# One decoder trunk on one core: GpSimd's arithmetic moved, masks as matmuls, query tiles in reverse

## The chip, the core and the metric

The kernel runs on one core of a Trainium2 chip. The metric is the device time of one execution in microseconds, as the median of several runs. The core's engines are called as the profile calls them: PE (TensorE; PEld are its weight loads), DVE (VectorE), ACT (ScalarE), POOL (GpSimd) and SP (SyncE, which issues most of the weight loads).

## The reference

Two decoder layers on 512 tokens of width 1024, all in float32. Each layer has three residual parts. The first mixes tokens with three groups of heads that share one input projection:

```python
h = rmsnorm(x, norm_mix[l])
proj = h @ w_in[l]
ya = diff_attention(aq, ak, av, lam, subln_a[l], lam_init)
yb = rmsnorm(stick_breaking(bq, bk, bv), norm_b_out[l])
yc = rmsnorm(chunk_spatial_gating(gelu(cu), gelu(cv), ...), norm_c_out[l])
x = x + concatenate([ya, yb, yc]) @ w_out[l]
```

Group A (4 heads, two causal softmax maps of dimension 64 per head, value dimension 128) gives `softmax(s0) - lam * softmax(s1)` times the values. Group B (4 heads of dimension 64) is strictly causal: with scores z, `w = exp(log_sigmoid(z) + after)`, where `after` is the sum of `log_sigmoid(-z)` over the later keys before the query, and w is 0 unless the key is before the query. Group C multiplies inside chunks of 128 tokens. Then follow a cross attention to 256 memory tokens and a mixture of 16 experts (two per token).

## The kernel before, in words

Tokens lie in four tiles of 128 partitions. Each engine runs a list of its own that is written out by hand; semaphores (`wait_ge`) tie the lists together. Nothing reorders them, so a wait stops all that stands behind it on that engine.

One layer runs through these stages:

1. *Products.* The input projection in six pieces (`ORDER`). Weights are split into a high and a low part (ACT copies to the high part in `split_high`, DVE subtracts in `split_low`), so that each product is three matmuls in a faster format. In the last three pieces PE counts product turns u = 0 to 23, and group B's four heads run between them: `b_scores` at u % 6 = 0, `b_suffix` at 3, `b_values` at 5. ACT and DVE make exp and log of the scores in between. POOL multiplies the diagonal blocks by a 0/1 mask twice per head (`masked`, lines 557 and 559), and PE waits for it (`b_sp`, `b_wm`).
2. *Turning.* 32 PE transposes in eight groups (`TURNED`, line 1678) bring A's queries and keys to `aT`; ACT and DVE copy them out alternately.
3. *Attention steps* i = 0 to 18 (`a_step` on PE, DVE and ACT), one for each query tile and head. Step i makes the scores of unit i (two maps; the causal mask is added by a matmul of an identity with `causal_b`), the transposes of unit i-2 and the value product of unit i-3. DVE takes the maxima of the scores (line 1247) and combines the two maps (lines 1255 to 1258), ACT takes the exponentials (line 810) and copies the transposes out. Units go from the first query tile (128 keys) to the last (512 keys).
4. *Output projection*, spread over steps 10 to 26. `mix_turn` turns half of a tile of the concatenated groups (line 1721), ACT and DVE split it (`mix_high`, line 847; `mix_low`), and `out_part` multiplies it with the split output weights, 12 matmuls for each of four parts of a tile. Before, features are dealt out with a stride of 8, so that each half holds features of all three groups, and the first part comes a step after the turn.
5. Cross attention, router, experts. Their lists are the same but for the order of tiles.

POOL's arithmetic between stages 1 and 4 is: the masks; the low part of the output weights (`out_low`, line 570, four pieces of 128x2048); and the scaling of B's and C's outputs into `xn` (lines 577, 581, 583).

Of the kernel before, what the change touches and what calls it, by code (L numbers as in the profile page):

```python
# [31 lines left out]
P = 128  # L32
D, S, DEPTH, M = 1024, 512, 2, 256
T, C, MT = S // P, D // P, M // P
H = 4
# [49 lines left out]
STEPS = T * H + 13  # L85
# [3 lines left out]
TURNED = ((0, 5), (4, 0), (1, 1), (5, 2), (2, 4), (6, 5), (3, 0), (7, 1))  # L89
# [30 lines left out]
def trunk(nc, x, mem, positions, norm_mix, w_in, lam_q1, lam_k1, lam_q2, lam_k2, subln_a,  # L120
# [4 lines left out]
    with ctx:  # L125
# [27 lines left out]
        strict = sb("strict", [P, P])  # L153
# [54 lines left out]
        bo = cut(ring[3], 0, T, 256)  # L208
# [3 lines left out]
        cuv = cut(work, 9216, T, 512)  # L212
# [5 lines left out]
        pa0 = [cut(work, 512 * n, 512) for n in range(3)]  # L218
        pa1 = [cut(work, 512 * n, 512) for n in (3, 4)]
        pT = cut(work, 2560, 2, 512)  # L220
        sq = cut(work, 3584, 512)
# [35 lines left out]
        def out_half(n, half):  # L257

            return ring_r[SPLIT_SLOTS[n]][:, half * HB:(half + 1) * HB]

# [37 lines left out]
        w_lo_dve, w_lo_pool = signal("w_lo_dve", 12), signal("w_lo_pool", 4)  # L298
# [3 lines left out]
        g_sq, g_ss, g_seed, g_out = (signal(n, k) for n, k in (("g_sq", 3), ("g_ss", 3), ("g_seed", 7), ("g_out", 7)))  # L302
# [5 lines left out]
        b_z, b_min, b_ln, b_sp = signal("b_z", 3 * H), signal("b_min", 3 * H), signal("b_ln", 3 * H), signal("b_sp", H)  # L308
        b_sfx, b_w, b_wm, b_pv, b_out = signal("b_sfx", 3 * H), signal("b_w", 3 * H), signal("b_wm", H + 2), signal("b_pv", H), signal("b_out", H)
# [55 lines left out]
        def w_lo(l, q):  # L365

            return w_lo_pool(l, q - 11) if q >= 12 else w_lo_dve(l, q + 1)
# [36 lines left out]
        def _(sp):  # L404
# [30 lines left out]
            for l in range(DEPTH):  # L435
# [64 lines left out]
        def _(pool):  # L500
# [4 lines left out]
            for m, v in ((ident, 0.0), (ident_b, 0.0), (causal_b, 0.0), (strict, 1.0), (strict_b, 1.0),  # L505
# [11 lines left out]
            select(strict, ALU.is_gt, 0.0, 0, -1, 1)  # L517
# [25 lines left out]
            for l in range(DEPTH):  # L543
# [1465 lines left out]
```

## Time and profile before

| | us |
|---|---|
| median of 3 runs | 1490.66 |
| lowest, highest | 1487.14, 1494.45 |
| the profiled execution's own time | 1492.01 |
| its span, first to last instruction | 1490.4 |
| PE busy in the span | 1308.6 (88%) |
| DVE, ACT, POOL busy | 978.9, 797.4, 164.5 |
| mean granted PE clock | 0.914 of full |

A busy PE is not a PE at its peak: matmuls are pipelined, and the clock that it is granted has two levels, shown as 1.00 (2.4 GHz) and 0.50 (1.2 GHz). Idle time of an engine matters only where another waits for it, so the stages are read one by one.

### The profile page before, as it was taken

The numbers are of one execution on the slowest core, as the hardware profiler recorded it, in microseconds if no ns is written. First come the engines' busy times: TensorE is split into PE (matmuls) and PEld (weight loads), VectorE is DVE, ScalarE is ACT, GpSimd is POOL, SyncE is SP. The second block draws the span as 40 slices with busy tenths as digits, with TensorE's granted clock in tenths as the row PEclk, the third lists the DMA queues.
The fourth block names the chain that finished last, engine by engine and source line by source line (L and its number), as shares of the span: only waits on it lengthen the run. The fifth ranks groups of instructions, "written<-read, shape, count | busy, mean of one in ns | idle before, by whom it ended". The sixth has DMA issues, their size and how long they took to land.

```text
span 1490.4 us, 17522 instructions
## 1 busy us (share of the span) xinstructions
PE 1308.6 (88%) x6228; PEld 1047.7 (70%) x6228; DVE 978.9 (66%) x1332; ACT 797.4 (54%) x1141; POOL 164.5 (11%) x143
## 2 busy tenths in 40 slices
PE   4999996999879999999849999689993899999980
PEld 3787773578667888888638877457863688888870
DVE  3544258654567888888574434775456788888865
ACT  3344434444425888887543433344342588878852
POOL 1000125000000000000050001500001100000002
PEclk9999995799979999999969999669995899999995
DMA  8131021015057999999542201300333699999925
GB/s 282 55 113 57 1 99 71 1 71 242 22 190 263 403 413 412 412 415 400 211 139 94 77 1 57 113 0 1 156 142 141 226 404 412 410 414 412 395 107 191
DMA packets 53136, 298.99 MB, mean 201 GB/s; under 512 B 8880, under 2 KB 11984, under 8 KB 39504
## 3 DMA queue, kind: packets, MB, share of 16 engines
q1 hardware_dynamic: 32192, 243.28, 41.4%
q0 software_dynamic: 9232, 33.98, 6.1%
q10 hardware_dynamic: 11648, 20.91, 3.7%
q8 instruction: 37, 0.61, 0.2%
q14 instruction: 27, 0.22, 0.0%
HBM read 274.03 MB, written 24.12 MB: 200 GB/s over the span
## 4 chain that ended last, share of the span: by engine, by line
PE 80%; DVE 11%; ACT 3%; issue 2%; DMA 1%; POOL 1%; ACTq 1%; POOLq 0%; DVEq 0%
PE bank L1512 71%; PE bank L1605 2%; PE bank L1878 2%; DVE ring_r L1018 2%; DVE st L1018 1%; PE bank L1594 1%; DVE work L1015 1%; PE bank L1931 1%; DVE X L1497 1%; PE bank L1525 1%; POOL work L539 1%; PE bank L1700 1%; DVE work L1258 1%; DVE X L1018 1%; DVE split_r L1047 1%
## 5 line engine op out<-in xcount | busy, mean ns | idle before, releaser
L1512 PE MATMUL bank<-ring_r,split_r 128*128 128x512 f32 (+1 forms) x2112 | 607.8, 387 | 9.7 <-DVE split_r L1018 6.1
L1512 PE MATMUL bank<-split_r 128*128 128x512 f32 x1536 | 497.9, 399 | 12.8 <-DVE split_r L1018 12.8
L1018 DVE TENSOR_TENSOR ring_r<-ring,split_r 128x2048 fp32r<-128x2048 f32 x192 | 433.8, 2287 | 58.0 <-ACT split_r L921 57.7
L1512 PEld LDWEIGHTS bank<-ring_r,split_r 128*128 128x128 f32 x2112 | 385.0, 191 | 87.8 <-DVE split_r L1018 6.9
L921 ACT ACTIVATE split_r<-ring 128x2048 fp32r<-128x2048 f32 x192 | 366.5, 1917 | 108.5 <-PE bank L1512 86.0
L1512 PEld LDWEIGHTS bank<-split_r 128*128 128x128 f32 x1536 | 292.2, 190 | 74.8 <-DVE split_r L1018 14.4
L1018 DVE TENSOR_TENSOR ring_r<-ring,ring_r 128x2048 fp32r<-128x2048 f32 (+1 forms) x24 | 50.7, 2114 | 128.0 <-ACT ring_r L719 127.9
L1018 DVE TENSOR_TENSOR split_r<-bank,split_r 128x512 fp32r<-128x512 f32 x112 | 74.6, 686 | 55.2 <-ACT split_r L847 33.2
L605 POOL DMA_INDIRECT work<-xn_dram,lists x32 | 54.0, 1688 | 473.9 <-PE bank L1878 428.9
L810 ACT ACTIVATE work<-bank,st 128x128 f32<-128x128 f32 (+3 forms) x64 | 33.7, 527 | 85.3 <-DVE st L1247 69.9
L1512 PE MATMUL bank<-ring 64*128 64x128 f32 (+3 forms) x128 | 71.8, 653 | 5.0 <-ACT work L810 3.0
L719 ACT ACTIVATE ring_r<-ring 128x2048 fp32r<-128x2048 f32 (+1 forms) x24 | 42.5, 1772 | 49.2 <-PE bank L1512 33.5
L1525 PE MATMUL bank<-ident,xn 128*128 128x128 f32 x192 | 29.0, 301 | 33.3 <-DVE xn L1015 25.4
L656 ACT ACTIVATE xn<-X 128x1024 f32<-128x1024 f32 x28 | 29.7, 1059 | 52.7 <-DVE X L1497 35.7
L1878 PE MATMUL bank<-ident,work 128*128 128x128 f32 x256 | 41.1, 285 | 16.7 <-DVE split_r L1018 10.5
L1525 PEld LDWEIGHTS bank<-ident,xn 128*128 128x128 f32 x192 | 26.4, 195 | 37.5 <-DVE xn L1015 26.3
L557 POOL TENSOR_TENSOR ring<-ring,strict 128x384 f32<-128x384 f32 x16 | 16.4, 1022 | 330.1 <-DVE ring L1018 268.5
L1878 PEld LDWEIGHTS bank<-ident,work 128*128 128x128 f32 x256 | 36.2, 195 | 21.9 <-DVE split_r L1018 13.1
L926 ACT ACTIVATE split_r<-bank 128x512 fp32r<-128x512 f32 x64 | 37.6, 588 | 25.6 <-PE bank L1878 25.6
L1247 DVE TENSOR_REDUCE st<-bank 128x1 f32<-128x128 f32 (+3 forms) x64 | 31.4, 491 | 23.4 <-PE bank L1512 22.2
L1512 PE MATMUL bank<-split_r,ring_r 128*128 128x512 f32 x192 | 45.9, 399 | 0.0
L962 ACT ACTIVATE work<-bank 128x512 f32<-128x512 f32 x64 | 34.5, 584 | 19.4 <-PE bank L1512 19.4
(221 smaller groups left out, 1458.7 us busy)
## 6 DMA issues: line engine op xcount, KB each, us to landing
ring<-in_w_gate SPq DMA_DIRECT2D x32, 2048.0 KB, 10.1
ring<-in_w_up SPq DMA_DIRECT2D x32, 2048.0 KB, 9.5
ring<-in_w_down SPq DMA_DIRECT2D x32, 2048.0 KB, 10.1
ring<-in_w_in SPq DMA_DIRECT2D x10, 2048.0 KB, 8.1
y_dram<-work ACTq DMA_DIRECT2D x32, 512.0 KB, 10.2
ring<-in_w_out SPq DMA_DIRECT2D x4, 2048.0 KB, 8.6
xn_dram<-xn POOLq DMA_DIRECT2D x2, 2048.0 KB, 8.0
X<-in_x SPq DMA_DIRECT2D x4, 512.0 KB, 7.7
```

The source lines that it names most:

```text
L605: pool.indirect_dma_start(out=xg[:, e % 2, :], out_offset=None, in_=xn_dram[:, :], in_offset=bass.IndirectOffsetOnAxis(ap=lists[:, e:e + 1 ...
L719: done(act, nc.scalar.activation(split_half(half, n)[0], piece_half(p, half, n), ACT.Copy), w_hi)
L810: done(act, nc.scalar.activation(o[:, 0:n], bank[A_BANK[(2 * i + m) % 3]][:, 0:n], ACT.Exp, bias=stat(MAXA + 2 * i + m), accum_out=stat(SU ...
L921: nc.scalar.activation(hi, w, ACT.Copy).then_inc(e_hi.sem, 1)
L926: nc.scalar.activation(xgT_r[:, a % 2, 0, 512 * half:512 * half + 512], bank[6][:, :], ACT.Copy).then_inc(xg_hi.sem, 1)
L962: nc.scalar.activation(yo[:, s, 512 * n:512 * n + 512], bank[4 + n][:, :], ACT.Copy).then_inc(y_out.sem, 1)
L1018: return nc.vector.tensor_tensor(o, a, b, op)
L1247: done(dve, nc.vector.reduce_max(stat(MAXA + 2 * i + m), bank[A_BANK[(2 * i + m) % 3]][:, 0:n], AX.X, negate=True), a_max)
L1512: return nc.tensor.matmul(o, w, v, start=first, stop=last)
L1525: ins = nc.tensor.transpose(bank[banks[half]][:, c * P:(c + 1) * P], xn[:, t, 4 * half + c::C], ident[:, :])
L1605: ins = nc.tensor.matmul(bank[bk][:, o + (k2 - kb) * P:o + (k2 - kb) * P + n], (neg_tri if k2 == kb else neg_one)[:, :], sp_buf[:, B_AT[k2 ...
L1878: ins = nc.tensor.transpose(bank[6][:, q * P:(q + 1) * P], xg[:, slot, 4 * half + q::C], ident[:, :])
```

## The change

- POOL's list keeps no arithmetic in the layers. B's masks become matmuls: `b_scores` adds `ident_b` times `later_b` (0 where the key is before the query, -1e30 elsewhere) to the diagonal block of each of a head's four score products. PE then waits for DVE (`b_max`) and ACT (`b_w`) directly.
- DVE takes the low parts of the output weights (`split_low` for pieces 12 to 15, at product turns 20 and 22 and steps 4 and 5) and the scaling of C (at turn 2) and B (at step 3), in place.
- A's query tiles, and with them all tiles up to the experts, run from the last to the first (`tile_at`).
- The output projection multiplies the half from B and C first, from step 8 on (`mix_turn` at steps 7 + 4t and 9 + 4t), and its weights are loaded as chunks of 128 successive features.
- Four of the eight turning groups move into the product turns 20 to 23; buffers move (A's maps to `hT`, the split mix to the old place of the maps, B's output to `cuv`).

Cut to its core:

```diff
--- before.py
+++ after.py
...
-STEPS = T * H + 13
+STEPS = T * H + 10
...
-TURNED = ((0, 5), (4, 0), (1, 1), (5, 2), (2, 4), (6, 5), (3, 0), (7, 1))
+TURNED = ((0, 5), (4, 5), (1, 5), (5, 5), (2, 5), (6, 6), (3, 7), (7, 4))
...
-        strict = sb("strict", [P, P])
+        later_b = sb("later_b", [P, P], BF16)
...
-        bo = cut(ring[3], 0, T, 256)
+        cuv = cut(work, 9216, T, 512)
+        bo = cuv[:, :, 256:512]
...
+        pa0 = [cut(h_flat, 512 * n, 512) for n in range(3)]
+        pa1 = [cut(h_flat, 512 * n, 512) for n in (3, 4)]
+        pT = cut(h_flat, 2560, 2, 512)
+        sq = cut(h_flat, 3584, 512)
...
-        mixT_r = [split_r[:, C * S + a:C * S + a + 2 * C * P].rearrange("p (w c s) -> p w c s", w=2, c=C) for a in (4096, 9216)]
+        mixT_r = [split_r[:, C * S + a:C * S + a + 2 * C * P].rearrange("p (w c s) -> p w c s", w=2, c=C) for a in (0, 2048)]
...
+        def tile_at(q):
+
+            return T - 1 - q
...
-                    load(f + W_OUT + n, wide(f + W_OUT + n, 512), columns(w_out[l], 512 * n, 512))
+                    load(f + W_OUT + n, wide(f + W_OUT + n, 512), w_out[l][:, 512 * n:512 * n + 512].rearrange("(c p) n -> p c n", c=C))
                 sp.wait_ge(*rotated(l, T))
-                sp.wait_ge(*b_wm(l, H + 1))
+                sp.wait_ge(*g_out(l, 3))
...
-            select(strict, ALU.is_gt, 0.0, 0, -1, 1)
+            select(later_b, ALU.is_gt, NEG, 0, -1, 1)
...
-                def masked(buf, sig):
-
-                    d = buf[:, 0:1536].rearrange("p (n s) -> p n s", n=3)[:, :, 0:P]
-                    done(pool, nc.gpsimd.tensor_tensor(d, d, strict[:, None, :].broadcast_to([P, 3, P]), ALU.mult), pool_step)
-                    d = buf[:, B_AT[3]:B_AT[3] + P]
-                    done(pool, nc.gpsimd.tensor_tensor(d, d, strict[:, :], ALU.mult), sig)
-
-                for n in range(H):
-                    pool.wait_ge(*b_max(l, n + 1))
-                    masked(ring[2][:, 0:1536], b_sp)
-                    pool.wait_ge(*b_w(l, 3 * n + 3))
-                    masked(ring[2][:, 1280:2816], b_wm)
-
-                def out_low(q):
-                    p, half, w = split_piece(l, q)
-                    pool.wait_ge(*w_hi(l, q + 1))
-                    done(pool, nc.gpsimd.tensor_tensor(ring_r[slot(p)][:, half * HB:(half + 1) * HB], ring[slot(p)][:, half * HB:(half + 1) * HB],
-                                                       out_half(q // 2 - 6, half).bitcast(F32), ALU.subtract), w_lo_pool)
-
-                out_low(12)
-                pool.wait_ge(*g_out(l, 3))
-                pool.wait_ge(*a_tr(l, 8))
-                b4, yb = (v.rearrange("p t (g d) -> p t g d", g=G) for v in (bo, xn[:, :, 512:768]))
-                done(pool, nc.gpsimd.tensor_tensor(yb, b4, stat(240, 16).rearrange("p (t g) -> p t g", t=T)[:, :, :, None]
-                                                   .broadcast_to([P, T, G, 64]), ALU.mult), b_wm)
-                a, n = ROWS["b_out"]
-                yb = xn[:, :, 512:768]
-                done(pool, nc.gpsimd.tensor_tensor(yb, yb, rows[:, None, a:a + n].broadcast_to([P, T, n]), ALU.mult), pool_step)
-                a, n = ROWS["c_out"]
-                done(pool, nc.gpsimd.tensor_tensor(xn[:, :, 768:1024], cuv[:, :, 0:256], rows[:, None, a:a + n].broadcast_to([P, T, n]),
-                                                   ALU.mult), b_wm)
-                for q in (13, 14, 15):
-                    out_low(q)
-
-                pool.wait_ge(*g_out(l, 7))
+                pool.wait_ge(*g_out(l, 8))
...
+                    if u in (20, 22):
+                        turned_queries(u - 20)
+                turned_queries(4)
+                turned_queries(6)
...
-                        r = i - 4 * t - 10
-                        if r in (0, 1):
-                            act.wait_ge(*mix_tp(l, 2 * t + r + 1))
+                        r = i - 4 * t - 7
+                        if r in (0, 2):
+                            act.wait_ge(*mix_tp(l, 2 * t + r // 2 + 1))
                             if t >= 2 and r == 0:
                                 act.wait_ge(*o_mm(l, 2 * t - 2))
-                            done(act, nc.scalar.activation(mixT_r[t % 2][:, 0, 4 * r:4 * r + 4, :],
+                            c = 4 - 2 * r
...
+                if q >= 12:
+                    r = slice(half * HB, (half + 1) * HB)
+                    done(dve, tt(ring_r[slot(p)][:, r], ring[slot(p)][:, r], out_half(q // 2 - 6, half).bitcast(F32), ALU.subtract), w_low)
+                    return
+                done(dve, tt(lo, piece_half(p, half, n), hi.bitcast(F32), ALU.subtract), w_low)
...
-                    if r == 4 and s < 5:
+                    if r == 4:
                         split_low(l, 2 * s + 2)
+                    if u == 22:
+                        split_low(l, 13)
...
+                        step(tt(c4, c4, stat(SEED, 16).rearrange("p (t g) -> p t g", t=T)[:, :, :, None]
+                                .broadcast_to([P, T, G, 64])))
+                        done(dve, tt(cuv[:, :, 0:256], cuv[:, :, 0:256], row("c_out")[:, None, :].broadcast_to([P, T, 256])), g_out)
...
+                    if u in (21, 23):
+                        turned_keys(u - 20)
+                turned_keys(5)
+                turned_keys(7)
...
+                        n = P * (tile_at(i // H) + 1)
...
+                        b4 = bo.rearrange("p t (g d) -> p t g d", g=G)
+                        step(tt(b4, b4, stat(240, 16).rearrange("p (t g) -> p t g", t=T)[:, :, :, None].broadcast_to([P, T, G, 64])))
+                        done(dve, tt(bo, bo, row("b_out")[:, None, :].broadcast_to([P, T, 256])), g_out)
+                    if i in (4, 5):
+                        split_low(l, 10 + i)
...
-                        r = i - 4 * t - 11
-                        if r in (0, 1):
-                            dve.wait_ge(*mixT_hi(l, 2 * t + r + 1))
-                            done(dve, tt(mixT_r[t % 2][:, 1, 4 * r:4 * r + 4, :], bank[3][:, :].rearrange("p (c s) -> p c s", c=4),
-                                         mixT_r[t % 2][:, 0, 4 * r:4 * r + 4, :].bitcast(F32), ALU.subtract), mixT_lo)
+                        r = i - 4 * t - 8
+                        if r in (0, 2):
+                            dve.wait_ge(*mixT_hi(l, 2 * t + r // 2 + 1))
+                            c = slice(4 - 2 * r, 8 - 2 * r)
+                            done(dve, tt(mixT_r[t % 2][:, 1, c, :], bank[3][:, :].rearrange("p (c s) -> p c s", c=4),
+                                         mixT_r[t % 2][:, 0, c, :].bitcast(F32), ALU.subtract), mixT_lo)
...
+                        ins = nc.tensor.matmul(bank[bk][:, o:o + P], ident_b[:, :], later_b[:, :], start=False, stop=False,
+                                               skip_group_check=True)
...
-                    pe.wait_ge(*b_sp(l, h + 1))
+                    pe.wait_ge(*b_max(l, h + 1))
...
-                    pe.wait_ge(*b_wm(l, h + 1))
+                    pe.wait_ge(*b_w(l, 3 * h + 3))
...
+                def turn(n):
+                    cc, b = TURNED[n]
+                    if n == 0:
+                        pe.wait_ge(*rotated(l, T))
+                        pe.wait_ge(*proj_act(l, 20))
+                    elif n < 4:
+                        pe.wait_ge(*(aT_dve(l, n // 2) if n % 2 == 0 else aT_act(l, n // 2 + 1)))
+                    elif n == 4:
+                        pe.wait_ge(*aT_dve(l, 2))
+                    elif n == 7:
+                        pe.wait_ge(*proj_dve(l, 8))
+                    for t in range(T):
+                        ins = nc.tensor.transpose(bank[b][:, t * P:(t + 1) * P], xn[:, t, cc * P:(cc + 1) * P], ident[:, :])
+                    ins.then_inc(a_tr.sem, 1)
...
+                                if u >= 20:
+                                    turn(u - 20)
+
+                for n in range(4, 8):
+                    turn(n)
...
-                        t, h = i // H, i % H
+                        t, h = tile_at(i // H), i % H
                         n = P * (t + 1)
+                        if i < H:
+                            pe.wait_ge(*aT_act(l, i + 1))
+                            pe.wait_ge(*aT_dve(l, i + 1))
                         for m in range(2):
                             job = 2 * i + m
+                            if job < 3:
+                                pe.wait_ge(*proj_dve(l, 8))
...
+                    q = tile_at(t)
                     if t or r:
                         pe.wait_ge(*mixT_lo(l, 2 * t + r))
-                    if r == 0:
-                        pe.wait_ge(*g_out(l, 4 + t))
-                        pe.wait_ge(*b_wm(l, H + 2))
+                    else:
+                        pe.wait_ge(*b_out(l, H))
+                        pe.wait_ge(*g_out(l, 4))
+                    if r:
+                        pe.wait_ge(*g_out(l, 5 + t))
                     for c in range(4):
-                        ins = nc.tensor.transpose(bank[3][:, c * P:(c + 1) * P], xn[:, t, 4 * r + c::C], ident[:, :])
+                        src = xn[:, q, c * P:(c + 1) * P] if r else bo[:, q, c * P:(c + 1) * P] if c < 2 else cuv[:, q, (c - 2) * P:(c - 1) * P]
...
-                    pe.wait_ge(*mixT_lo(l, 2 * t + half + 1))
-                    pe.wait_ge(*w_lo(l, 12 + 2 * n + half))
-                    if half == 0 and t:
+                    pe.wait_ge(*mixT_lo(l, 2 * t + 2 - half))
+                    if t == 0:
+                        pe.wait_ge(*w_lo(l, 15))
+                    if half and t:
...
-                        r = i - 4 * t - 10
-                        if 1 <= r <= 4:
-                            out_part(t, (r - 1) % 2, (r - 1) // 2)
+                        r = i - 4 * t - 8
+                        if 0 <= r <= 3:
+                            out_part(t, r % 2, 1 - r // 2)
                     for t in range(T):
-                        r = i - 4 * t - 10
-                        if r in (0, 1):
-                            mix_turn(t, r)
-                    if i in (24, 25):
-                        cross_norm(i - 24)
+                        r = i - 4 * t - 7
+                        if r in (0, 2):
+                            mix_turn(t, r // 2)
+                    if i in (20, 22):
+                        cross_norm(i // 2 - 10)
...
```

## Rows read from the trace of the kernel before

**Rows 1.** Windows by stage: us, then busy us (instructions) of PE, PEld, DVE, ACT, POOL, clock

```profile
118.00:214.00 96.00, 96.00 (x443) 75.11 (x444) 40.29 (x65) 36.58 (x52) 13.83 (x17) 1.00 0.13 45
...
214.00:256.00 42.00, 26.82 (x119) 17.70 (x117) 33.72 (x52) 16.34 (x42) 22.71 (x7) 0.63 0.28 100
```

**Rows 2.** Timeline, turning transposes of both layers: start, us, engine, line, shapes

```profile
217.32 3.66 PE L1678 MATMUL bank<-ident,xn 128*128 128x128 f32 x32
...
936.97 3.66 PE L1678 MATMUL bank<-ident,xn 128*128 128x128 f32 x32
```

**Rows 3.** Chain that ended last: start, us, what; scores of B, third cross tile

```profile
117.98 2.35 PE bank L1594 x8
...
349.86 0.88 PE bank L1525 x8
...
1066.64 0.88 PE bank L1525 x8
```

**Rows 4.** Timeline, DVE and POOL in the first attention steps

```profile
233.93 2.08 DVE L1018 TENSOR_TENSOR st<-st 128x1 f32<-128x1 f32 x1
...
236.04 2.45 DVE L1015 TENSOR_SCALAR work<-work,st 128x128 f32<-128x128 f32 x1
...
238.49 13.65 POOL L570 TENSOR_TENSOR ring_r<-ring,ring_r 128x2048 fp32r<-128x2048 f32 x3
...
238.53 4.60 DVE L1258 SCALAR_TENSOR_TENSOR work<-work,st 128x128 f32<-128x128 f32 x1
...
244.28 3.30 DVE L1018 TENSOR_TENSOR st<-st 128x1 f32<-128x1 f32 x1
...
247.62 4.67 DVE L1015 TENSOR_SCALAR work<-work,st 128x256 f32<-128x256 f32 x1
```

**Rows 5.** Windows of 2 us, columns as in rows 1

```profile
224.00:226.00 2.00, 1.15 (x6) 0.82 (x6) 1.54 (x7) 1.90 (x6) 0.00 (x0) 0.79 0.46 178
...
254.00:256.00 2.00, 2.00 (x5) 1.01 (x5) 1.86 (x5) 0.93 (x3) 0.00 (x0) 0.50 0.00 0
...
280.00:282.00 2.00, 2.00 (x10) 1.60 (x10) 0.00 (x0) 1.41 (x8) 0.00 (x0) 1.00 0.00 0
```

**Rows 6.** Timeline, PE at the lower clock: scores of 384 columns

```profile
257.93 1.65 PE L1512 MATMUL bank<-ring 64*128 64x384 f32 x2
...
259.72 1.65 PE L1512 MATMUL bank<-ring 64*128 64x384 f32 x2
```

**Rows 7.** Timeline, PE at the upper clock: scores, transposes, value product, output product

```profile
221.88 0.46 PE L1512 MATMUL bank<-ring 64*128 64x128 f32 x2 [0.90 <-ACT ring L800]
...
222.43 0.49 PE L1512 MATMUL bank<-ring 64*128 64x128 f32 x2
...
282.69 1.12 PE L1512 MATMUL bank<-ring 64*128 64x512 f32 x2
...
285.03 0.50 PE L1700 MATMUL bank<-ident,work 128*128 128x128 f32 x3
...
285.95 2.99 PE L1512 MATMUL bank<-ring_r,split_r 128*128 128x512 f32 x12
...
304.58 1.06 PE L1512 MATMUL bank<-work 128*128 128x128 f32 x8
```

**Rows 8.** DVE by line and shape, 100 to 260: busy us, mean ns, idle before

```profile
L1018 DVE TENSOR_TENSOR ring_r<-ring,ring_r 128x2048 fp32r<-128x2048 f32 x6 | 13.8, 2292 | 45.2 <-ACT ring_r L719 45.2
...
L1018 DVE TENSOR_TENSOR work<-work,st 128x1024 f32<-128x1024 f32 x1 | 1.2, 1224 | 0.0
```

**Rows 9.** Timeline, DVE's maximum and combine of 512 columns

```profile
291.48 0.69 DVE L1247 TENSOR_REDUCE st<-bank 128x1 f32<-128x512 f32 x1 [0.52 <-PE bank L1512]
...
298.38 0.17 DVE L1255 RECIPROCAL st<-st 128x2 f32<-128x2 f32 x1
...
299.30 0.75 DVE L1258 SCALAR_TENSOR_TENSOR work<-work,st 128x512 f32<-128x512 f32 x1
```

**Rows 10.** Timeline, a wait in the tail of the output projection

```profile
336.32 3.05 PE L1512 MATMUL bank<-ring_r,split_r 128*128 128x512 f32 x12 [1.53 <-DVE split_r L1018]
```

More of the change, by code:

```diff
@@ L776, in b_weights, with turned_queries @@
                         done(act, nc.scalar.activation(w_buf[:, a:a + n], bank[B_BANK[j]][:, 0:n], ACT.Exp), b_w)
+                def turned_queries(n):
+                    cc, b = TURNED[n]
+                    act.wait_ge(*a_tr(l, n + 1))
+                    done(act, nc.scalar.activation(aT[:, cc, :], bank[b][:, :], ACT.Copy, scale=0.125), aT_act)
                 for u in range(24):
@@ L796, in _ @@
                         b_weights(u // 6)
-                for n in range(0, 8, 2):
-                    cc, b = TURNED[n]
-                    act.wait_ge(*a_tr(l, n + 1))
-                    done(act, nc.scalar.activation(aT[:, cc, :], bank[b][:, :], ACT.Copy, scale=0.125), aT_act)
+                    if u in (20, 22):
+                        turned_queries(u - 20)
+                turned_queries(4)
+                turned_queries(6)
                 def a_step(i):
                     if i < U:
-                        t, n = i // H, P * (i // H + 1)
+                        n = P * (tile_at(i // H) + 1)
                         if i >= 3:
@@ L1032, in norm_tile @@
                 newton(1, D, at)
+                t = t if name == "mix" else tile_at(t)
                 if name == "ffn":
-                    if t == 0:
+                    if at == 0:
                         dve.wait_ge(*gain_loaded(l, 1))
-                    done(dve, nc.vector.scalar_tensor_tensor(xn[:, t, :], X[:, t, :], stat(SEED + t), rows[:, 0:D], ALU.mult, ALU.mult),
+                    done(dve, nc.vector.scalar_tensor_tensor(xn[:, t, :], X[:, t, :], stat(SEED + at), rows[:, 0:D], ALU.mult, ALU.mult),
                          norm_xn[name])
@@ L1210, in b_breaks, with turned_keys @@
                              b_max if j == 2 else dve_step)
+                def turned_keys(n):
+                    cc, b = TURNED[n]
+                    dve.wait_ge(*a_tr(l, n + 1))
+                    done(dve, nc.vector.tensor_copy(aT[:, cc, :], bank[b][:, :]), aT_dve)
                 for u in range(24):
@@ L1235, in _ @@
                         b_breaks(u // 6)
-                for n in range(1, 8, 2):
-                    cc, b = TURNED[n]
-                    dve.wait_ge(*a_tr(l, n + 1))
-                    done(dve, nc.vector.tensor_copy(aT[:, cc, :], bank[b][:, :]), aT_dve)
+                    if u in (21, 23):
+                        turned_keys(u - 20)
+                turned_keys(5)
+                turned_keys(7)
                 b_copy(H - 1)
@@ L1522, in norm_tile @@
                 pe.wait_ge(*norm_xn[name](l, t + 1))
+                t = t if name == "mix" else tile_at(t)
                 for half in range(2):
@@ L1698, in a_step @@
                             pe.wait_ge(*a_pt(l, u))
-                        for kb in range(u // H + 1):
+                        for kb in range(tile_at(u // H) + 1):
                             ins = nc.tensor.transpose(bank[4][:, kb * P:(kb + 1) * P], pa0[u % 3][:, kb * P:(kb + 1) * P], ident[:, :])
```

96 lines of the change are left out of this document (40 added, 56 removed).

## The prediction

> **What bounds the kernel now.** I read the windows by stage first, then the timeline of the stage that stands out. In the product stage (first layer, 118 to 214 us) PE is busy 96.00 of 96.00 us at clock 1.00, DVE 40.29, ACT 36.58, POOL 13.83 [rows 1]: PE is the bound, work that leaves POOL gives nothing there, and a matmul that is added costs its whole length. In the next 42 us PE is busy 26.82, and its mean clock is 0.63 [rows 1]. The change can gain only from here to the end of the output projection. I count that stage from the end of the turning transposes (217.32 + 3.66 = 220.98) to the turning of the third cross-attention tile (349.86): 128.9 us; in the second layer from 940.63 to 1066.64: 126.0 us [rows 2, 3]. The cross attention and the experts keep their instructions; only the order of tiles turns round.
>
> Why PE waits is seen on DVE. At 233.93 a multiply of one element a partition takes 2.08 us, at 244.28 another 3.30; three small tile operations take 2.45, 4.60 and 4.67 [rows 4]. Together that is 17.10 us. They end as GpSimd's instructions end: three of those fill 238.49 to 252.14, 4.55 each, and DVE's end at 243.13, 247.58 and 252.29. Undisturbed, a division of two elements takes 0.17 and an operation on 512 columns 0.75 [rows 9], so that five with at most 256 columns take 1.4 (estimate): 15.7 us a layer are lost to GpSimd running beside DVE, and PE's transposes wait for the last of these operations.
>
> The clock is the second loss. PE had the upper level (2.4 GHz) until about 225 (mean 0.79 from 224 to 226), after small 128-column scores with gaps; it had the lower (1.2 GHz), as from 254 to 256, until 1.00 returned at 280, when the first output products had begun [rows 5]. A map's score of 384 columns takes 1.79 us at the lower level (257.93 to 259.72) [rows 6].
>
> **The change part by part.**
>
> *Masks by TensorE: a cost.* 16 matmuls a layer are added in the product stage, four to a head, and nothing covers them. Group A's scores have just this form, 64-row products followed by an identity matmul that adds the mask: 0.55 us from score to score at 128 columns (221.88 to 222.43), 2.34 for two at 512 (282.69 to 285.03) [rows 7]. Group B's four products have 512, 384, 256 and 128 columns, so with masks 4 x (0.55 + 1.17) / 2 = 3.44, against 2.35 on the chain now [rows 3]: 1.1 a head, **4.4 a layer**. The low end is a mask hidden among other products, 0; a gain is excluded, as PE has no gap there. I take 4.4, as the same form is measured. The Trainium skill, "TensorE: Matmul & The Clock Gate", section Back-to-back issue gap, gives about 81 ns for one 128-column matmul in a stream of load and matmul pairs; by that the 16 would cost 1.3 a layer, an estimate, and the sum below would be 3.1 a layer shorter.
>
> *GpSimd's arithmetic gone: a gain of up to 15.7 a layer,* the DVE time above. On GpSimd's queue the gain row's load moves up; it still waits for the last group scale.
>
> *What DVE takes over.* Two of the four output-weight splits and the c_out pass fall in the product stage, where DVE has over 50 us free [rows 1]: nothing, and if that cover went, 2 x 2.29 + 1.22 [rows 8]. In the attention steps it gets two splits at 2.29 (steps 4 and 5) and two passes of 1024 columns at 1.22 (step 3) [rows 8]: 7.0 us in front of the scores' maxima, on which ScalarE's exponentials, and so PE, wait.
>
> *Long query tiles first.* The first eight of sixteen steps now have 512 and 384 columns and no output product beside them; those begin in step 8. PE's work there at the upper level: four steps of scores at 2.34 and four at 1.93 (between 1.10 and 2.34 by columns), 17.1; transposes of 22 blocks at 3.66 / 32 [rows 2] and value products of 19 at 1.06 / 4 [rows 7], 2.5 and 5.0; a turn: in all 25.0. DVE's: 16 maxima at 0.69 or less with gaps, 10.5; four combines of 512 columns at 1.67 (298.38 to 300.05) and three shorter ones, 11.2 [rows 9]; sums, Newton steps, copy 2.9 (estimates from passes of like size); the 7.0 taken over; a start of 1.3: **33**. So DVE is the bound of these steps, not PE. Behind it stands the first output product: step 7's exponentials, ScalarE's squares, the split of the turned half, some 5.3 after the last maximum, which ends 1.5 before DVE's 33, and another 1.3 of small waits: it begins at 38 and ends, with 12 matmuls in 2.99 [rows 7], at **41.4**.
>
> *The rest, steps 9 to 23.* 15 output products at 3.0 are 45.0; scores 8.9, transposes 1.7, value products 5.0; seven turns at 0.5, two cross turns 1.9 [rows 3]; and four waits for turned and split halves of the mix. Such a wait is 1.53 in the tail now [rows 10], twice a layer; the new order, turn, two products, turn, gives four, two of them partly filled: 5.4. Sum **71.4**.
>
> *Half B, C ahead, chunks by feature.* The order within a sum of products changes, not its length. The weight rows come in the same 2 KB runs. SP's loads wait for the same value head and, behind it, for DVE's Newton steps in place of GpSimd's scaling; what is queued behind them is needed after the stage: nothing.
>
> *Turning moved up.* The same 32 transposes; four groups stand in the product turns. PE now waits before the fifth group for DVE's copy out of the shared bank, behind it the other groups and the first scores: **0.9**, the length of the wait for the last copy now, before 221.88 [rows 7], which the new order spares; between 0 and twice that.
>
> Without the clock: 41.4 + 71.4 + 0.9 + 4.4 = 118.1 a layer against 128.9 and 126.0: 10.8 + 7.9 = 18.7 gained.
>
> *The clock.* In steps 3 to 8 PE waits for DVE a quarter of the time or more, and it lost its clock in such gapped work before [rows 5]. At the lower level its work takes 1.79 us for about 1.0 (384 columns by interpolation) [rows 6, 7]. Up to the end of step 8 that work, with step 8's 2.7 and the first product, is 31 at the upper level, spread over 41.4. Fall at 17: some 12.8 are done, the other 18.4 take 33, ending at 50, 8 later. Fall at 26: 11.6 left, 21, ending at 47 at most and at 45 if the clock is back within the product: 4 later. I take **6 a layer**: 12.
>
> Forecast: 18.7 - 12 = 6.7 gained. The profiled execution took 1492.01 (its span and 1.6 around it), the median is 1490.66, 1.35 below; from the first it gives 1485.3, from the median 1484.0: **1484**.
>
> **The rivals.**
>
> *The clock holds* until the first output product: it costs nothing, 1490.7 - 18.7 = **1472**. For it: PE is busy most of the time, and with long scores. Against it: it fell at 225 behind gaps of under 1 us [rows 5, 7].
>
> *The clock falls at the start (slower).* The turning and its 0.9 wait come just before, and all of it runs at the lower level: 31.2 x 1.79 = 55.8, 14.4 later than 41.4, so 28.8 lost against 18.7: **1501**. It decides from a cost of 9.3 a layer, which is a fall before about 15 us into the stage. Against it: long scores leave PE no gap in the first steps.
>
> *Masks nearly free:* the added weights load while the product before still runs, as those of the head's own products mostly do now [rows 3]; 2 x 4.4 less than the forecast, **1475**. Against it: A's rows [rows 7]. By the pair price of the Trainium skill named above it would be 1478.
>
> *It does not do what it says:* if the long DVE instructions are not GpSimd's doing, 31 more, **1515**. The common ends [rows 4] speak against it.
>
> **How the numbers follow.** Forecast 0.50 (its own range 1478 to 1491), clock holds 0.22, falls at the start 0.14, masks nearly free 0.12, not as it says 0.02. About 0.5% (7.5 us) is what a measurement tells from no change. Faster (under 1483): 0.22, most of 0.12, and 0.12 of the forecast, which lies at the bound: 0.45. Slower (over 1498): 0.14 and 0.02: 0.16. Same: 0.39. The range 1469 to 1501 takes in the holding clock with masks at less than their full price, and reaches to the slower case's time.
>
> **What would show it.** No DVE operation on one or 128 columns over 0.4 us in the stage; group B's scores at about 3.4 a head; PE's waits in steps 3 to 8 named by DVE's combine; a wait of over 2 us before the first output product; four waits of 1 to 1.5 in the tail; the granted clock at 0.50 for 10 to 30 us before step 8 and 1.00 after. Wrong would be the forecast if the clock stays at 1.00 there, or is at 0.50 from the first score on, or if the eight first steps take much more or less than 41 us at the upper level.

## The result, and the profile after

| | before | after |
|---|---|---|
| median of the runs, us | 1489.61 (1487.14 to 1494.45, 4 runs) | 1469.73 (1463.56 to 1471.76, 4 runs) |
| ratio of the times, 95% interval | | 0.9856, 0.9817 to 0.9895 |
| profiled execution: span, us | 1490.4 | 1468.7 |
| busy us of PE, DVE, ACT, POOL | 1308.6, 978.9, 797.4, 164.5 | 1298.5, 969.1, 797.3, 91.0 |

The change takes 1.44% off, 19.9 us between the medians and 21.7 between the two profiled spans. The forecast was 6.7: the sign was right and the time lies just inside the range (1469 to 1501), but the gain is three times what was summed.

First the windows of the two stretches of [rows 1], in the same columns (us, then busy us and instructions of PE, PEld, DVE, ACT and POOL, then the granted clock):

```profile
118.00:214.00 96.00, 96.00 (x442) 72.44 (x442) 41.20 (x66) 36.18 (x51) 0.00 (x0) 1.00 0.13 45
214.00:256.00 42.00, 37.20 (x170) 24.15 (x169) 32.17 (x52) 19.65 (x39) 0.00 (x0) 0.92 0.28 100
```

The product stage is as full of PE work as it was; taking away what GpSimd did there brought nothing, as expected. In the second stretch PE is busy 37.20 of 42 us instead of 26.82, at a mean clock of 0.92 instead of 0.63; part of that is product work, as the stage behind it now starts 4.5 us later.

Where the 21.7 us arise is read from four marks in the timelines of PE: the first score of group A and the start of the turning of the third cross-attention tile, in each layer. Before, they stand at 221.88 and 349.69, 941.53 and 1066.48 (the chain in [rows 3] has the turnings 0.17 later). After, with the end of the turning transposes in the first row:

```profile
224.45 1.97 PE L1633 MATMUL bank<-ident,xn 128*128 128x128 f32 x16 [0.85 <-DVE ring L1199]
226.35 1.12 PE L1510 MATMUL bank<-ring 64*128 64x512 f32 x2
...
335.88 1.04 PE L1524 MATMUL bank<-ident,xn 128*128 128x128 f32 x8
...
934.73 1.12 PE L1510 MATMUL bank<-ring 64*128 64x512 f32 x2
...
1044.18 1.04 PE L1524 MATMUL bank<-ident,xn 128*128 128x128 f32 x8
```

| stretch, us | before | after | difference | by the prediction |
|---|---|---|---|---|
| start to first score | 221.9 | 226.4 | +4.5 | +4.4 |
| first score to third turning, first layer | 127.8 | 109.5 | -18.3 | -9.0 |
| from there to the next layer's first score | 591.8 | 598.9 | +7.0 | +4.4 |
| first score to third turning, second layer | 125.0 | 109.5 | -15.5 | -6.2 |
| from there to the end | 423.9 | 424.5 | +0.6 | 0 |

The prediction's own column is its 41.4 + 71.4 + 6 for the clock, 118.8, against the two stages, and 4.4 for the masks. So it was the stage that was missed, by 9.3 us in each layer; none of the extra gain came from outside it. Of the 7.0, 4.3 are the masks, as the head's period shows below. Another 1.6 are a fall of the clock in the second layer's products: from 900 to 914 us its mean is 0.88, and 24 product matmuls take 7.12 in the chain, where the same 24 took 5.53 in the first layer. The last 1.1 were not followed up.

Next, the stage's first eight steps, on DVE (timeline; where [rows 4] had 4.60, 3.30 and 4.67):

```profile
236.51 0.17 DVE L1247 RECIPROCAL st<-st 128x2 f32<-128x2 f32 x1
236.71 0.16 DVE L996 TENSOR_TENSOR st<-st 128x1 f32<-128x1 f32 x1
236.90 0.49 DVE L993 TENSOR_SCALAR hT<-hT,st 128x512 f32<-128x512 f32 x1
237.43 0.75 DVE L1250 SCALAR_TENSOR_TENSOR hT<-hT,st 128x512 f32<-128x512 f32 x1
...
242.41 1.22 DVE L996 TENSOR_TENSOR work<-work,st 128x1024 f32<-128x1024 f32 x1
243.66 1.22 DVE L996 TENSOR_TENSOR work<-work,rows 128x1024 f32<-128x1024 f32 x1
...
247.81 2.29 DVE L996 TENSOR_TENSOR ring_r<-ring,ring_r 128x2048 fp32r<-128x2048 f32 x1
```

Each operation has its undisturbed length again (0.17, 0.16, 0.49 and 0.75), and what DVE took over costs what was priced: 1.22 a pass, 2.29 a split. Apart from gaps of 0.03 to 0.05 DVE works without a break from 231.4 to 261.2.

The granted clock (windows of 2 us, of the same stretch; columns as above):

```profile
240.00:242.00 2.00, 1.33 (x5) 0.39 (x4) 1.79 (x7) 1.94 (x4) 0.00 (x0) 1.00 0.02 4
242.00:244.00 2.00, 1.54 (x8) 1.14 (x7) 1.90 (x4) 0.81 (x3) 0.00 (x0) 0.68 0.40 61
244.00:246.00 2.00, 2.00 (x10) 1.77 (x9) 1.93 (x3) 0.41 (x1) 0.00 (x0) 0.50 0.87 365
246.00:248.00 2.00, 2.00 (x7) 0.84 (x7) 1.83 (x6) 1.90 (x6) 0.00 (x0) 0.97 1.04 426
```

Worked out from the means of such windows, it falls to the lower level at 242.7, behind a window in which PE was busy 1.33 of 2 us, and is back at 246.1. A second such fall follows from 253.0 to 256.4, and three more in the second layer, each of 3.4 us. No output product had begun. Before, the clock was down from 225 to 280 [rows 5].

Last, PE at the end of the eight steps and in the tail (timeline; in square brackets the wait before a row, and for whom):

```profile
261.76 0.83 PE L1510 MATMUL bank<-work,hT 128*128 128x128 f32 x6
265.02 3.01 PE L1510 MATMUL bank<-ring_r,split_r 128*128 128x512 f32 x12 [2.42 <-DVE split_r L996]
267.96 0.70 PE L1510 MATMUL bank<-ring 64*128 64x256 f32 x2
...
304.88 3.02 PE L1510 MATMUL bank<-ring_r,split_r 128*128 128x512 f32 x12 [1.27 <-DVE split_r L996]
307.74 0.27 PE L1710 MATMUL bank<-ident,hT 128*128 128x128 f32 x1
...
312.98 5.76 PE L1510 MATMUL bank<-ring_r,split_r 128*128 128x512 f32 x24 [1.32 <-DVE split_r L996]
318.58 0.60 PE L1735 MATMUL bank<-ident,work 128*128 128x128 f32 x4
320.70 3.03 PE L1510 MATMUL bank<-ring_r,split_r 128*128 128x512 f32 x12 [1.53 <-DVE split_r L996]
...
329.35 3.04 PE L1510 MATMUL bank<-ring_r,split_r 128*128 128x512 f32 x12 [1.54 <-DVE split_r L996]
```

The first output product begins 38.7 us after the first score and ends at 267.96, 41.5 after the turning (224.45 + 1.97 = 226.42); the prediction had 41.4 at the upper level and 47 with the clock's price. The five waits for the split of a turned half are there as it named them; in the second layer, where a fall ends just ahead of the first product, its wait is 1.05 instead of 2.42.

### The profile page after: what moved, and what is told of

The parts are those of the page before. It is cut to its first block, busy times and chain, and to the rows that moved or that the text cites. A ratio compares the mean times of both kernels' runs of the same rounds, so it can differ in the third digit from the quotient of the medians.

```text
span 1468.7 us, 17535 instructions
## 1 busy us (share of the span) xinstructions
PE 1298.5 (88%) x6260; PEld 1040.6 (71%) x6260; DVE 969.1 (66%) x1346; ACT 797.3 (54%) x1141; POOL 91.0 (6%) x97
## 4 chain that ended last, share of the span: by engine, by line
PE 80%; DVE 11%; ACT 4%; issue 3%; DMA 1%; POOL 1%; ACTq 1%; POOLq 0%; DVEq 0%
PE bank L1510 70%; PE bank L1606 2%; PE bank L1894 2%; PE bank L1593 2%; DVE ring_r L996 2%; PE bank L1947 1%; PE bank L1524 1%; DVE X L1495 1%; DVE st L1239 1%; POOL work L543 1%; DVE split_r L996 1%; DVE X L996 1%; DVE st L996 1%; DVE hT L993 1%; DVE split_r L1026 1%
## 5 line engine op out<-in xcount | busy, mean ns | idle before, releaser
L1510 PEld LDWEIGHTS bank<-split_r 128*128 128x128 f32 x1536 | 292.8, 191 | 75.1 <-DVE split_r L996 14.4
L996 DVE TENSOR_TENSOR ring_r<-ring,ring_r 128x2048 fp32r<-128x2048 f32 (+1 forms) x32 | 69.1, 2159 | 133.7 <-ACT ring_r L691 131.6
L787 ACT ACTIVATE hT<-bank,st 128x512 f32<-128x512 f32 (+3 forms) x64 | 33.8, 527 | 59.0 <-DVE st L1239 57.9
L1510 PE MATMUL bank<-ring 64*128 64x512 f32 (+3 forms) x128 | 52.6, 491 | 5.8 <-ACT hT L787 5.8
L1510 PE MATMUL bank<-work,ring 128*128 128x64 f32 (+1 forms) x224 | 38.0, 330 | 7.6 <-issue 7.6
L1510 PE MATMUL bank<-ring,work 128*128 128x512 f32 (+1 forms) x128 | 43.6, 490 | 1.1 <-ACT work L873 1.1
```

Source lines behind the costliest of these rows:

```text
L787: done(act, nc.scalar.activation(o[:, 0:n], bank[A_BANK[(2 * i + m) % 3]][:, 0:n], ACT.Exp, bias=stat(MAXA + 2 * i + m), accum_out=stat(SU ...
L996: return nc.vector.tensor_tensor(o, a, b, op)
L1510: return nc.tensor.matmul(o, w, v, start=first, stop=last)
```

## The experiments

All times are medians; where two kernels are compared, each one's ratio to the kernel before stands beside it. "Stage" is the stretch from the first score to the third turning, of the profiled execution.

**e1, two splits back on GpSimd.** Is it GpSimd that stretched DVE's operations?

```diff
-                    if i in (4, 5):
-                        split_low(l, 10 + i)
...
+                for q in (14, 15):
+                    p, half, w = split_piece(l, q)
+                    pool.wait_ge(*w_hi(l, q + 1))
+                    r = slice(half * HB, (half + 1) * HB)
+                    done(pool, nc.gpsimd.tensor_tensor(ring_r[slot(p)][:, r], ring[slot(p)][:, r],
+                                                       out_half(q // 2 - 6, half).bitcast(F32), ALU.subtract), w_pool)
```

> The changed kernel, but the last two output-weight splits (14 and 15) are done by GpSimd again, in attention steps 2 to 6, as in the kernel before. Theory 1 (GpSimd running beside DVE stretches DVE's operations): DVE is freed of 2 x 2.29 = 4.6 us a layer, but its operations are held until GpSimd's two instructions end; two of the three that cost 15.7 us a layer before are back, 10.5, so 6 us a layer are lost: 12 us slower than the changed kernel, 1482, and DVE operations on one element a partition of 2 us or more between 235 and 250 us. Theory 2 (the gain is not from GpSimd but from the order of tiles and the clock): DVE has 4.6 us a layer less to do where it is the bound, so 9 us faster, 1461, with DVE's small operations at 0.17 us.

Measured: 1476.42 us, ratio 0.9923 (0.9903 to 0.9943), against 0.9856 (0.9817 to 0.9895) of the changed kernel. The stage takes 115.6 and 115.4 us, 6.0 more in each layer. The timelines of POOL and DVE of e1:

```profile
236.22 4.96 POOL L562 TENSOR_TENSOR ring_r<-ring,ring_r 128x2048 fp32r<-128x2048 f32 x1 [216.09 <-ACT ring_r L695]
249.37 4.50 POOL L562 TENSOR_TENSOR ring_r<-ring,ring_r 128x2048 fp32r<-128x2048 f32 x1 [8.19 <-ACT ring_r L695]
```

```profile
236.84 4.37 DVE L999 TENSOR_SCALAR st<-st 128x16 f32<-128x16 f32 x1
...
249.53 4.76 DVE L1256 SCALAR_TENSOR_TENSOR hT<-hT,st 128x384 f32<-128x384 f32 x1
```

A DVE operation on 16 columns, 0.17 without GpSimd, takes 4.37 and ends at 241.21, GpSimd's at 241.18; one of 0.62 takes 4.76 and ends at 254.29, GpSimd's at 253.87. The two instructions cost DVE 4.20 + 4.14 = 8.3 us and spare it 2 x 2.29 = 4.6. DVE is thus 3.7 later, less than the 6 of the expectation, but the stage is 6.0 longer. PE has nothing at all to do from 242 to 246 in this run, and its clock is at 0.50 from 244 to 250 and from 254 to 264. In that second fall DVE waits for PE before two maxima, 1.10 us at 258.85 and 1.24 at 260.65, where the changed kernel has no wait (258.56); PE's scores follow each other there at 1.79 us (256.88 to 258.67), against 0.97 at the upper level (256.89 to 257.86 in the changed kernel). These 2.3 are the rest of the 6.0. The medians differ by 6.7 and not by the 12 of the two stages; in the profiled executions 4.5 of it come back before the first score (221.82 against 226.35), for the reason in the last section. Theory 2, by which the time should have fallen, is out. The Trainium skill ("SBUF — State Buffer", section Who interferes with whom) says that of a VectorE operation and a GpSimd operation that need the ports they share, the one that issues second blocks until the other has finished; the common ends in this trace agree.

**e2, without the masks.** What do the 16 matmuls a layer cost?

```diff
-                        ins = nc.tensor.matmul(bank[bk][:, o:o + P], ident_b[:, :], later_b[:, :], start=False, stop=False,
-                                               skip_group_check=True)
```

> The changed kernel without group B's 16 mask matmuls a layer, so that B's scores above the diagonal are not masked; nothing else is left out. Theory 1 (each mask costs its whole place in the stream of 64-row products, as group A's): the head's chain falls from 3.58 to 2.35 us, 4.9 us a layer, 9.8 us faster than the changed kernel: 1460. Theory 2 (a mask costs what a pair in a stream does, 1.3 us a layer): 2.6 us faster, 1467. Theory 3 (part of a mask's time is given back, as the head's next link waits for ScalarE and DVE anyway): in between, 4 to 6 us.

Measured: 1459.33 us, ratio 0.9790 (0.9775 to 0.9805): 10.4 less than the changed kernel, 5.2 a layer. Its chain has the 2.35 of [rows 3] again for a head's scores, against 3.58 with masks (118.03 to 121.61 in the chain after): 1.23 / 4 = 0.31 us for a mask. From head to head the period is 26.65 with masks and 25.58 without, 4.3 a layer. The chains of the kernel after and of e2, from one head to the next:

```profile
118.03 1.05 PE bank L1593 x2
...
144.68 1.05 PE bank L1593 x2
```

```profile
117.93 2.35 PE bank L1593 x8
...
143.51 2.35 PE bank L1593 x8
```

Theory 1 holds. The pair price of the Trainium skill ("TensorE: Matmul & The Clock Gate", section Back-to-back issue gap, about 81 ns) does not agree with the 0.31 us of these rows, and for this kernel the rows decide.

This run also gave, unasked, a test of a longer fall of the clock. In its first layer the clock fell 10 us into the stage and stayed down for 17 (windows of e2; columns as above):

```profile
232.00:234.00 2.00, 1.49 (x2) 0.50 (x2) 1.86 (x5) 1.90 (x6) 0.00 (x0) 0.54 0.00 0
234.00:248.00 14.00, 14.00 (x44) 8.51 (x44) 12.53 (x24) 9.17 (x17) 0.00 (x0) 0.50 0.39 152
248.00:250.00 2.00, 2.00 (x10) 1.62 (x9) 1.89 (x4) 1.14 (x3) 0.00 (x0) 0.69 0.00 0
```

```profile
261.50 4.34 PE L1510 MATMUL bank<-ring_r,split_r 128*128 128x512 f32 x12 [2.43 <-DVE split_r L996]
```

Its first score is at 222.18, so the first output product begins 39.3 us later; in its second layer, where the clock was down from 935 to 946 and from 956 to 959, it is 38.6. A fall of 17 us moved the first product by 0.7. (The stage as a whole is 111.9 in the first layer and 109.6 in the second, as the clock fell again behind the wait of 2.43 and the first product took 4.34 instead of 3.0.) PE is busy 14.00 of 14 us there, and DVE still 12.53: at the lower level PE's work takes just a little longer than DVE's. The prediction's own working, given the end of this fall as well as its start, comes to the same (an estimate): of 31.2 us spread over 41.4, 7.5 are done at 10 us, 9.5 in the 17 us at the lower level, and the other 14.2 end at 41.2.

**e3, tiles from first to last.** What is the order worth?

```diff
         def tile_at(q):
 
-            return T - 1 - q
+            return q
```

The halves of the cross attention's queries are exchanged to go with it.

> The changed kernel with the query tiles from first to last, all else as it is. Theory 1 (in the stage DVE sets the time of the first eight steps and PE that of the rest, whatever the order; long first only fills the tail better): the granted clock may be at 0.50 in the short first steps, but comes back within a few us, and the time is 2 to 8 us more than that of the changed kernel, 1472 to 1478. Theory 2 (the long tiles are what gives the clock back): the clock is at 0.50 from about 228 us until the first output products, some 25 us in each layer, PE falls behind DVE, and the time is 12 to 25 us more, 1482 to 1495.

Measured: 1474.95 us, ratio 0.9896 (0.9875 to 0.9917); the stage takes 113.4 and 113.0, 3.8 and 3.6 more than with the long tiles first. The clock (windows of e3):

```profile
232.00:234.00 2.00, 1.48 (x6) 1.00 (x6) 1.90 (x4) 0.92 (x4) 0.00 (x0) 0.72 0.06 16
234.00:262.00 28.00, 25.07 (x70) 14.21 (x70) 23.02 (x57) 17.00 (x50) 0.00 (x0) 0.50 0.20 75
262.00:264.00 2.00, 2.00 (x7) 1.51 (x6) 1.57 (x4) 0.00 (x0) 0.00 (x0) 0.60 0.00 0
```

Each theory has one half right. The size is that of theory 1. The clock does what theory 2 said: it is down for 31 us and comes back only after the first output product has begun (259.47), as in the kernel before; the same in the second layer, from 943 to 974. So the order did have to do with how long the clock is down. The two orders differ by 3.7 a layer, whatever part of that is the clock's: with the short tiles first, the first eight steps also hold less work (the first product begins 31.3 us after the first score), and the rest holds more. Without GpSimd and with short tiles first, the stage is already 14.4 and 11.9 shorter than before. That is the worth of all the other parts of the change together; what the earlier output projection (from step 8, with the half of B and C first) and the moved turning groups bring by themselves was not tried.

**e4, waits filled.** Do the short falls cost anything?

```diff
                         for m in range(2):
+                            if 3 <= i <= 7:
+                                for _ in range(2):
+                                    mm(bank[7][:, :], ident_b[:, :], causal_b[:, None, :].broadcast_to([P, T, P]))
                             job = 2 * i + m
...
                     if 0 <= u < U:
+                        if 3 <= i <= 7:
+                            for _ in range(2):
+                                mm(bank[7][:, :], ident_b[:, :], causal_b[:, None, :].broadcast_to([P, T, P]))
                         pe.wait_ge(*a_comb(l, u + 1))
```

> The changed kernel with six matmuls of 512 bf16 columns (products that nobody reads, about 0.22 us each at the upper level) added to each of the attention steps 3 to 7, in front of the waits of TensorE. Theory 1 (the two or three falls of the granted clock there, 3.4 us each, are hidden behind DVE): the granted clock stays at 1.00 from 226 us to the first output product, and the time is the same within 3 us, 1467 to 1473. Theory 2 (the falls cost what the prediction put on them, or a part): with the clock at 1.00 the stage ends earlier, 4 to 12 us faster, 1458 to 1466. If the added matmuls end up on the chain, it is slower, at most 5 x 1.3 = 6.6 us a layer.

Measured: 1472.33 us, ratio 0.9872 (0.9847 to 0.9897), not to be told from the changed kernel. In the first layer the clock is held (windows of e4):

```profile
228.00:240.00 12.00, 11.81 (x36) 3.93 (x36) 9.74 (x19) 6.90 (x16) 0.00 (x0) 1.00 0.34 131
240.00:252.00 12.00, 11.99 (x65) 6.51 (x64) 11.31 (x21) 8.23 (x14) 0.00 (x0) 1.00 0.46 177
252.00:264.00 12.00, 11.13 (x60) 6.00 (x59) 10.25 (x20) 6.68 (x21) 0.00 (x0) 1.00 0.00 1
```

up to the first output product, which begins 38.7 us after the first score (228.04 to 266.71), the same 38.7 as with the two falls. DVE ends its last combine before it 34.87 us after the first score (262.91), in the changed kernel 34.86 (261.21). The falls of the changed kernel cost nothing up to there, theory 1: a full clock gains nothing in these steps, as DVE is the later of the two. The stage is yet longer, 111.1 and 111.7. In the first layer the clock fell during the wait before the first product, which took 4.59 instead of 3.01:

```profile
266.71 4.59 PE L1510 MATMUL bank<-ring_r,split_r 128*128 128x512 f32 x12 [2.42 <-DVE split_r L996]
```

In the second layer the clock fell despite the added work, for about 10 us from 946, and the product began after 40.8, 2.2 later: with the added work PE no longer fits beside DVE at the lower level.

**v1 and v2, what the waits suggest.** If DVE sets the first eight steps, and the five waits for a turned half lie on PE's path behind them, then turning earlier and taking splits out of the eight steps must both pay. v1 moves the squares, the scaling and the turns of a tile up by one step; v2 does the last two splits in steps 7 and 9 as well.

```diff
-                        r = i - 4 * t - 7
+                        r = i - 4 * t - 6
                         if r in (0, 2):
                             mix_turn(t, r // 2)
```

v2 has this as well:

```diff
-                    if i in (4, 5):
-                        split_low(l, 10 + i)
+                    if i in (7, 9):
+                        split_low(l, 15 if i == 7 else 14)
...
                     if t == 0:
-                        pe.wait_ge(*w_lo(l, 15))
+                        pe.wait_ge(*w_lo(l, 12 + 2 * n + half if n else 13))
```

> The changed kernel with each half of the mix turned one attention step earlier (the products stay in their steps): the squares, the scaling and the two turns of a tile move up by one step, ScalarE takes the turned half ahead of the squares, and VectorE splits it behind the step's maxima. Theory 1 (the five waits of TensorE for the split of a turned half, 2.42, 1.27, 1.32, 1.53 and 1.54 us in the first layer, 8.1 in all, are on the path): they go, the stage from the first score to the turning of the third cross tile falls from 109.5 to 102 to 105 us, and the time to 1455 to 1461. Theory 2 (the waits come back at another place, since VectorE sets the pace up to step 8): the first product begins where it did, 38.7 us after the first score, only the four waits of the tail go, 5.7 a layer at most, 1459 to 1466. Theory 3 (earlier squares and splits delay the maxima): no gain, 1468 to 1474.

> As v1_turn_earlier, and the last two output-weight splits move from VectorE's steps 4 and 5 to its steps 7 and 9 (the later half first; TensorE waits for each only where it uses it). Theory 1 (VectorE's work is the length of the first eight steps, as the prediction summed it): 4.6 us go from there, the first product begins 31 to 35 us after the first score, and the time is 5 to 9 us less than that of v1. Theory 2 (those steps are held by the clock or by TensorE's own work as well): the first product begins at most 2 us earlier, and the time is that of v1 within 3 us.

Measured: v1 1458.15 us, ratio 0.9776 (0.9752 to 0.9799); v2 1451.79, ratio 0.9740 (0.9717 to 0.9763). Both beat the two kernels of this case, v2 the changed one by 18 us. (The profiled execution of v2 is the fastest of its six, 10.2 below their median.)

In v1 the waits for `split_r` are gone; the list of PE's waits from 226 to 340 us has 1.6 us for ScalarE's exponentials as its largest entry. But the first product begins no earlier (40.4 and 38.4 us after the first score): up to there the time is DVE's, as theory 2 said. The stage takes 106.2 and 103.4 against 109.5. The time, 1458.15, is the one that theory 1 gave, though its stage of 102 to 105 was met in one layer only. In the first layer the clock was down from 244 to 265, on into the first product, which began 1.9 later and took 4.06:

```profile
262.65 4.06 PE L1516 MATMUL bank<-ring_r,split_r 128*128 128x512 f32 x12
```

In v2 the first product begins without a wait after 34.9 us (221.88 to 256.81) and 33.3, within theory 1's 31 to 35 and 5 earlier than in v1; the stage takes 100.4 and 99.4:

```profile
256.81 2.98 PE L1516 MATMUL bank<-ring_r,split_r 128*128 128x512 f32 x12
```

Taking 4.6 us of work from DVE shortens the eight steps by about as much, so it is DVE that bounds them. Little more is to be had this way: in the first layer of v2 DVE already waits for PE, 1.64 us at 247.63, behind a fall of the clock.

## Why the prediction was off

**The step that failed is the clock: how long a fall lasts.** The prediction took 6 us a layer for a fall at 17 to 26 us into the stage that lasts until the output products, "the granted clock at 0.50 for 10 to 30 us before step 8". The falls began where it had put them, 16 and 27 us behind the first score in the first layer (242.7 and 253.0), and at 11, 21 and 32 us in the second. But each ended after 3.4 us, and the clock was back for good 9 us ahead of the first output product in the first layer and 3 in the second. PE, with some 25 us of work beside DVE's 33, made up for them: the first product begins 38.7 us after the first score with the two falls and, in e4, with none. The price was 0 where 6 had been put. This is 12 of the 15 us by which the profiled gain exceeds the forecast.

The working itself, a slow clock on PE's work less PE's room beside DVE, was not what failed: it allows for e2's fall of 17 us, as shown there, which moved the product by 0.7. For a fall that does last to the product there is the first layer of v1, down from 22 to 43 us behind the first score: its product began 1.9 later than in v1's second layer and its stage is 2.8 longer, less than the 4 to 8 that the working has for falls at 26 and at 17. That is one layer of one execution. Why a fall ends after 3.4 us in the changed kernel, after 17 in e2 and after 31 in e3 stays open; PE was busy 14.00 of 14 us during the one of 17.

"The clock holds", at 1472 and 0.22, was the nearest of the cases to the time, but not by its own reason: the clock did fall, and the falls were too short to count.

**The rest, steps 9 to 23, was a size.** 71.4 predicted, measured from 267.96 to 335.88, 67.9, in the second layer as well: 3.5 a layer, 7 in all. Fifteen products were put at 3.0, the length of a row; but rows of PE overlap. From start to start, as 304.88 to 307.74, a product followed by transposes takes 2.86, and 24 matmuls in one row 5.60 (312.98 to 318.58): together 42.9 for the fifteen, not 45.0. The four waits were 5.7 for 5.4. What is left for scores, transposes, value products and turns is 19.3, where 21.0 had been summed; most of the difference is in the value products, 3.8 from start to start where 5.0 had come from a row's length.

Those two make 19, which would have forecast a gain of 25.7. What took 4.0 of it back is the 7.0 of the table beside the 4.4 priced, with the fall at 900 us that no step had, the 0.6 at the end, and tenths.

**What held.** The eight steps: 41.4 predicted, 41.5 measured, with DVE the bound (the prediction's terms, 33 - 1.5 + 5.3 + 1.3 + 2.99, add to 41.1). DVE ended at 34.8 after the turning, for 33 and 1.3 of small waits. GpSimd's share: DVE's long operations are gone, and e1 brings them back. The masks: 4.4 predicted, 4.3 a layer in the head's period and 5.2 in the times of e2, whose intervals leave some 3 either way; the rival by which they were nearly free is out. The wait before the fifth turning group: 0.9 predicted, 0.85 in both layers. The start of the first product was forecast at 38 and came at 38.6, in the first layer behind a wait of 2.42, as the text had asked for a wait of over 2. "Falls at the start", the slower case, did not occur, and no run here tried its price of 14.4 a layer: in e3 the clock was down for 31 of the first 35 us, but over the short tiles.

**A sign that missed.** PE's waits in steps 3 to 8 were to be named by DVE's combine. Only 0.3 us of them are; the larger ones name ScalarE's exponentials:

```profile
236.67 1.12 PE L1510 MATMUL bank<-ring 64*128 64x512 f32 x2 [0.98 <-ACT hT L787]
...
241.45 0.91 PE L1510 MATMUL bank<-ring 64*128 64x384 f32 x2 [0.67 <-ACT hT L787]
...
251.53 0.91 PE L1510 MATMUL bank<-ring 64*128 64x384 f32 x2 [1.15 <-ACT hT L787]
```

DVE stands behind them by one step: ScalarE's exponentials waited for DVE's maxima, 2.61 us at 235.84 and 1.27 at 250.81.

## What to carry to other kernels

Before pricing a slow clock, name the engine that sets the stretch, and ask how long the fall lasts as well as when it begins: the price is the slowed work less the room beside the bound, and here it was 0 for falls of 3.4 us, 0.7 for one of 17 and 2.3 in e1, where PE had just stood still. Take the cost of a repeated piece of work from start to start of its rows, not from their lengths. When an engine is relieved of disturbance, look at what was put on it instead: here the two splits that had gone into VectorE's eight steps gave another 6.4 us (v2 against v1) once they stood a few steps later.

## What the runs showed of the hardware

In the first layer 32 products of 64 columns follow a wait of 1.22 us, and their time differs between the profiled executions. In the kernel before, after, e2, e3 and e4 they took 5.1 to 5.6 us, in e1, v1 and v2 3.75 or 3.76. The two forms, of the kernel after and of e1 (timelines of PE):

```profile
97.39 5.27 PE L1510 MATMUL bank<-work,wsT 128*128 128x64 f32 x32 [1.22 <-DVE work L996]
```

```profile
96.05 3.76 PE L1514 MATMUL bank<-work,wsT 128*128 128x64 f32 x32 [1.22 <-DVE work L1002]
```

In the first the clock is 0.92 from 96 to 100 us and 0.50 from 100 to 104, in the second 1.00 in both. The change touches nothing of this on PE. From there to the first score it is 129.0 us in the first and 125.8 in the second: 3.2 us that are no part of the change. This is why stages were compared here, and not spans of single profiles. It is seen in the profiles, one for each kernel; no run was made to take the wait away.

The clock also fell where PE had no gap, in the second layer's products of the kernel after (window, columns as above):

```profile
900.00:914.00 14.00, 14.00 (x61) 10.11 (x61) 10.23 (x29) 4.50 (x7) 0.00 (x0) 0.88 0.43 150
```

In the kernel before, the same window has 1.00.
